# Streaming-encoder block on 8 cores: mean square and epsilon out of one ScalarE square over a padded row, and another order of the final norm and its stores

**Profiler page.** One profiled execution on the slowest core, in us unless ns is written; L12 is line 12 of the kernel. 1 busy time (PEld: TensorE's weight loads), 2 busy tenths in 40 slices (PEclk: granted clock), 3 DMA queues, 4 the chain that ended last, 5 costly groups with the idle time before them and its releaser, 6 DMA issues.

```text
span 406.1 us, 6186 instructions; the slowest of 8 cores (401.6 to 406.1 us)
## 1 busy us (share of the span) xinstructions
PE 391.7 (96%) x2381; PEld 338.3 (83%) x2381; DVE 258.1 (64%) x393; ACT 220.0 (54%) x350; POOL 24.6 (6%) x48
## 2 busy tenths in 40 slices
PE   6999799999989999999999999999999999999993
PEld 2789799999989989888888888888888888889982
DVE  2762789987888777667888654455455446446425
ACT  3664679877666567627555544345344444534304
POOL 0001210010120200200100000000000000000001
PEclk9999899999999999999999999999999999999998
DMA  6999465444553429243283965654655655552002
GB/s 192 285 267 261 146 213 162 151 156 158 190 186 144 156 56 330 82 151 109 56 311 103 343 213 167 208 193 169 204 178 190 196 179 195 179 189 99 2 0 103
DMA packets 21772, 69.77 MB, mean 172 GB/s; under 512 B 2800, under 2 KB 4080, under 8 KB 21744
## 3 DMA queue, kind: packets, MB, share of 16 engines
q1 hardware_dynamic: 21024, 68.33, 51.9%
q10 hardware_dynamic: 720, 1.05, 0.9%
HBM read 68.33 MB, written 1.05 MB: 171 GB/s over the span
## 4 chain that ended last, share of the span: by engine, by line
PE 85%; DMA 6%; SPq 3%; DVE 2%; issue 1%; ACT 1%; POOLq 0%; POOL 0%; DVEq 0%; ACTq 0%
PE bank L335 23%; PE bank L336 22%; PE bank L337 22%; DMA x_in<-in_x 3%; PE bank L761 3%; PE bank L762 3%; PE bank L763 3%; DMA stage<-in_w 3%; PE bank L1238 1%; PE bank L689 1%; SPq L448 1%; SPq L1324 1%; PE bank L587 1%; PE bank L786 1%; PE bank L854 1%
## 5 line engine op out<-in xcount | busy, mean ns | idle before, releaser
L312 DVE TENSOR_TENSOR w_lo<-stage,w_hi 128x1024 fp32r<-128x1024 f32 x48 | 58.7, 1225 | 49.7 <-ACT w_hi L303 49.5
L303 ACT ACTIVATE w_hi<-stage 128x1024 fp32r<-128x1024 f32 x48 | 50.7, 1060 | 64.8 <-PE bank L337 64.8
L335 PE MATMUL bank<-w_hi,xo_lo 128*128 128x512 f32 (+1 forms) x192 | 71.6, 373 | 2.3 <-DVE w_lo L330 1.9
L337 PE MATMUL bank<-w_hi,xo_hi 128*128 128x512 f32 (+1 forms) x192 | 70.6, 368 | 0.0
L336 PE MATMUL bank<-w_lo,xo_hi 128*128 128x512 f32 (+1 forms) x192 | 70.6, 368 | 0.0
L312 DVE TENSOR_TENSOR wkg_lo<-stage,wkg_hi 128x1024 fp32r<-128x1024 f32 x26 | 31.6, 1224 | 29.8 <-ACT wkg_hi L303 29.6
L335 PEld LDWEIGHTS bank<-w_hi,xo_lo 128*128 128x128 f32 x192 | 36.2, 188 | 10.3 <-DVE w_lo L330 3.4
L337 PEld LDWEIGHTS bank<-w_hi,xo_hi 128*128 128x128 f32 x192 | 36.2, 188 | 6.1
L303 ACT ACTIVATE wkg_hi<-stage 128x1024 fp32r<-128x1024 f32 x26 | 27.2, 1058 | 25.5 <-PE bank L337 25.5
L336 PEld LDWEIGHTS bank<-w_lo,xo_hi 128*128 128x128 f32 x192 | 36.2, 189 | 5.7
L335 PE MATMUL bank<-wkg_hi,xt_lo 128*128 128x272 f32 (+1 forms) x128 | 39.0, 305 | 0.0
(11 more groups left out here) (206 smaller groups left out, 756.4 us busy)
## 6 DMA issues: line engine op xcount, KB each, us to landing
stage<-in_w SPq DMA_DIRECT2D x86, 512.0 KB, 3.7
x_in<-in_x SPq DMA_DIRECT2D x16, 512.0 KB, 3.9
xt_in<-in_xt SPq DMA_DIRECT2D x14, 512.0 KB, 4.6
stage<-in_w ACTq DMA_DIRECT2D x4, 256.0 KB, 8.1
stage<-in_w SPq DMA_DIRECT2D x4, 256.0 KB, 9.2
x_own<-in_x SPq DMA_DIRECT2D x2, 512.0 KB, 9.8
out<-x_own SPq DMA_DIRECT2D x4, 256.0 KB, 2.1
stage<-in_w SPq DMA_DIRECT2D x2, 408.0 KB, 6.5
```

What stands on the lines that cost most here:

```text
L303: ins = nc.scalar.activation(hi, stage[n % STAGE][:, c], ACT.Copy)
L312: ins = nc.vector.tensor_tensor(lo, stage[n % STAGE][:, c], hi.bitcast(F32), ALU.subtract)
L335: nc.tensor.matmul(o, a_l, b_h, start=first, stop=False)
L337: return nc.tensor.matmul(o, a_h, b_h, start=False, stop=last)
```

**Starting point.**

| what | value |
|---|---|
| median of 3 runs | 406.55 us (404.81 to 420.62) |
| profiled execution, its own time | 408.07 us |
| its span on the slowest core (core 4) | 406.1 us |
| spans of the other cores | 401.6 to 403.8 us |
| busy: PE, DVE, ACT, POOL | 391.7, 258.1, 220.0, 24.6 us |
| chain that ended last: PE, DMA, SPq, DVE | 85%, 6%, 3%, 2% |
| last slice of 40 (10 us): PE, DVE, ACT busy, in tenths | 3, 5, 4 |

**Reference program.**

```python
def rms_norm(x, w):
    xf = x.astype(jnp.float32)
    y = xf * lax.rsqrt(jnp.mean(xf * xf, axis=-1, keepdims=True) + RMS_EPS)
    return (y * w.astype(jnp.float32)).astype(x.dtype)

def reference(...):
    ...
        hn = rms_norm(h, norm1_w[l])
        proj = hn @ w_in[l]                     # q, k, v of sliding-window attention; q, k, v, gates of gated linear attention
        ...
        mix = jnp.concatenate([swa_out.astype(hn.dtype), gla_out], axis=-1) @ w_out[l]
        h = h + mix
        hn2 = rms_norm(h, norm2_w[l])
        h = h + (jax.nn.silu(hn2 @ w_gate[l]) * (hn2 @ w_up[l])) @ w_down[l]
    return rms_norm(h[:, META_PAD + N_META:], final_norm_w)
```

**Modification.**

- The buffers x_own and x_in get a 1025th column beside each row of 1024. GpSimd sets it once to the square root of 1024 times epsilon. ScalarE's square is taken with a scale of 1024 to the power of -1/2, over 1025 columns in the first norm and over 512 and 513 columns in the two others, so that its running sum is mean square plus epsilon. Rows of tile 1 of both buffers, and the tensors behind them, begin at other addresses.
- First norm: GpSimd's multiply-and-add over the 128 x 1 sums is gone, the power stays.
- Second and last norm: VectorE adds the two halves in one instruction of 128 x 1 in place of two.
- The end: VectorE scales tile 0 half 0 between the two adds of tile 1. For tile 1, ScalarE now scales half 0 and VectorE half 1, where the multiplication by the weight and by the scale is one instruction. SyncE stores three pieces; ScalarE's own queue stores tile 1 half 0.

```diff
-        x_own = alloc("x_own", [P, OWN, D])
-        x_in = alloc("x_in", [P, 2, D])
+        own_pad = alloc("x_own", [P, OWN, D + 1])
+        in_pad = alloc("x_in", [P, 2, D + 1])
+        x_own, x_in = own_pad[:, :, 0:D], in_pad[:, :, 0:D]
...
-        ms = alloc("ms", [P, TILES])
...
-        state = alloc("state", [P, CHUNKS, 2, DV])
+        state_pad = alloc("state", [P, CHUNKS * 2 * DV + 1])
+        state = state_pad[:, 0:CHUNKS * 2 * DV].rearrange("p (c a v) -> p c a v", c=CHUNKS, a=2)
...
-        ms2 = alloc("ms2", [P, 2, OWN, 2])
+        ms2 = alloc("ms2", [P, 2, OWN])
...
-        junk = state[:].rearrange("p c a v -> p (c a v)")[:, 0:D]
+        junk = state_pad[:]
...
             if m > 0:
                 act.wait_ge(ss_ready, m)
-            src = x_own[:, m, :] if m < OWN else x_in[:, m % 2, :]
-            nc.scalar.activation(junk, src, ACT.Square, accum_out=ss[:, m:m + 1]).then_inc(ss_ready, 1)
+            else:
+                act.wait_ge(half_set, 3)
+            src = own_pad[:, m, :] if m < OWN else in_pad[:, m % 2, :]
+            nc.scalar.activation(junk, src, ACT.Square, scale=D ** -0.5, accum_out=ss[:, m:m + 1]).then_inc(ss_ready, 1)
 
         def norm1_rstd(pool, m):
             pool.wait_ge(ss_ready, m + 1)
-            nc.gpsimd.tensor_scalar(ms[:, m:m + 1], ss[:, m:m + 1], 1.0 / D, EPS, ALU.mult, ALU.add).then_inc(ms_ready, 1)
-            pool.wait_ge(ms_ready, m + 1)
-            nc.gpsimd.tensor_tensor(rstd[:, m:m + 1], ms[:, m:m + 1], neg_half[:, 0:1], ALU.pow).then_inc(rstd_ready, 1)
+            nc.gpsimd.tensor_tensor(rstd[:, m:m + 1], ss[:, m:m + 1], neg_half[:, 0:1], ALU.pow).then_inc(rstd_ready, 1)
 
...
-            nc.scalar.activation(junk[:, 0:HALF], x_own[:, t, half * HALF:(half + 1) * HALF], ACT.Square,
+            nc.scalar.activation(junk[:, 0:HALF + half], own_pad[:, t, half * HALF:(half + 1) * HALF + half], ACT.Square, scale=D ** -0.5,
                                  accum_out=ss2[:, turn, t, half:half + 1]).then_inc(ss2_ready, 1)
 
-        def h_mean(dve, turn, t, half):
-
-            n = 2 * OWN * turn + 2 * t + half
-            dve.wait_ge(ss2_ready, n + 1)
-            if half == 0:
-                nc.vector.tensor_scalar(ms2[:, turn, t, 0:1], ss2[:, turn, t, 0:1], 1.0 / D, EPS, ALU.mult,
-                                        ALU.add).then_inc(ms2_ready, 1)
-            else:
-                dve.wait_ge(ms2_ready, n)
-                nc.vector.scalar_tensor_tensor(out=ms2[:, turn, t, 1:2], in0=ss2[:, turn, t, 1:2], scalar=1.0 / D,
-                                               in1=ms2[:, turn, t, 0:1], op0=ALU.mult, op1=ALU.add).then_inc(ms2_ready, 1)
+        def h_mean(dve, turn, t):
+
+            dve.wait_ge(ss2_ready, 2 * (OWN * turn + t + 1))
+            nc.vector.tensor_scalar(ms2[:, turn, t:t + 1], ss2[:, turn, t, 1:2], ss2[:, turn, t, 0:1], None,
+                                    ALU.add).then_inc(ms2_ready, 1)
 
         def h_rstd(pool, turn, t):
-            pool.wait_ge(ms2_ready, 2 * OWN * turn + 2 * t + 2)
-            nc.gpsimd.tensor_tensor(rs2[:, turn, t:t + 1], ms2[:, turn, t, 1:2], neg_half[:, 0:1], ALU.pow).then_inc(rs2_ready, 1)
+            pool.wait_ge(ms2_ready, OWN * turn + t + 1)
+            nc.gpsimd.tensor_tensor(rs2[:, turn, t:t + 1], ms2[:, turn, t:t + 1], neg_half[:, 0:1], ALU.pow).then_inc(rs2_ready, 1)
...
-        def final_scale(eng, t, half):
-
-            c = slice(half * HALF, (half + 1) * HALF)
-            eng.wait_ge(fin_weighted, 2 * t + half + 1)
-            eng.wait_ge(rs2_ready, OWN + t + 1)
-            if half:
-                eng.wait_ge(ss2_ready, 2 * OWN + 2 * t + 2)
-                ins = nc.scalar.activation(x_own[:, t, c], hs[:, t, c], ACT.Copy, scale=rs2[:, 1, t:t + 1])
-            else:
-                ins = nc.vector.tensor_scalar(x_own[:, t, c], hs[:, t, c], rs2[:, 1, t:t + 1], None, ALU.mult)
-            ins.then_inc(fin_ready[half], 1)
+        def scale_weighted(dve):
+            c = slice(0, HALF)
+            dve.wait_ge(fin_weighted, 1)
+            dve.wait_ge(rs2_ready, OWN + 1)
+            nc.vector.tensor_scalar(x_own[:, 0, c], hs[:, 0, c], rs2[:, 1, 0:1], None, ALU.mult).then_inc(fin_ready, 1)
+
+        def scale_and_store(act, t):
+            c = slice(0, HALF) if t else slice(HALF, D)
+            act.wait_ge(fin_weighted, 3 if t else 2)
+            act.wait_ge(rs2_ready, OWN + t + 1)
+            act.wait_ge(ss2_ready, 2 * OWN + 2 * t + 2)
+            nc.scalar.activation(x_own[:, t, c], hs[:, t, c], ACT.Copy, scale=rs2[:, 1, t:t + 1]).then_inc(act_scaled, 1)
+            if t == OWN - 1:
+                act.wait_ge(act_scaled, OWN)
+                act.dma_start(out[t][:, c], x_own[:, t, c]).then_inc(stored, 16)
+
+        def scale_and_weight(dve):
+            c = slice(HALF, D)
+            dve.wait_ge(rs2_ready, 2 * OWN)
+            nc.vector.scalar_tensor_tensor(out=x_own[:, 1, c], in0=x_own[:, 1, c], scalar=rs2[:, 1, 1:2], in1=fwb[:, c],
+                                           op0=ALU.mult, op1=ALU.mult).then_inc(fin_ready, 1)
...
-                for t in range(OWN):
-                    for half in range(2):
-                        c = slice(half * HALF, (half + 1) * HALF)
-                        sp.wait_ge(fin_ready[half], t + 1)
-                        sp.dma_start(out[t][:, c], x_own[:, t, c]).then_inc(stored, 16)
+                for scaled, count, t, c in ((fin_ready, 1, 0, slice(0, HALF)), (act_scaled, 1, 0, slice(HALF, D)),
+                                            (fin_ready, 2, 1, slice(HALF, D))):
+                    sp.wait_ge(scaled, count)
+                    sp.dma_start(out[t][:, c], x_own[:, t, c]).then_inc(stored, 16)
...
-                for t in range(OWN):
-                    for half in range(2):
-                        h_squares(act, 1, t, half)
-                for t in range(OWN):
-                    final_scale(act, t, 1)
+                h_squares(act, 1, 0, 0)
+                h_squares(act, 1, 0, 1)
+                h_squares(act, 1, 1, 0)
+                h_squares(act, 1, 1, 1)
+                scale_and_store(act, 0)
+                scale_and_store(act, 1)
 
             @block.gpsimd
             def _(pool):
                 nc.gpsimd.memset(neg_half[:], -0.5).then_inc(half_set, 1)
+                for pad in (own_pad, in_pad):
+                    nc.gpsimd.memset(pad[:, :, D:D + 1], (EPS * D) ** 0.5).then_inc(half_set, 1)
...
-                h_mean(dve, 0, 0, 0)
-                h_mean(dve, 0, 0, 1)
+                h_mean(dve, 0, 0)
                 norm2(dve, 0)
                 units(N_FFN + 2)
                 residual(dve, 1, 0)
                 norm2_lo(dve, 0)
-                h_mean(dve, 0, 1, 0)
                 residual(dve, 1, 1)
                 units(N_FFN + 3)
-                h_mean(dve, 0, 1, 1)
+                h_mean(dve, 0, 1)
...
                     final_weight(dve, 0, half)
-                    h_mean(dve, 1, 0, half)
-                for half in range(2):
-                    final_add(dve, 1, half)
-                final_scale(dve, 0, 0)
-                for half in range(2):
-                    final_weight(dve, 1, half)
-                    h_mean(dve, 1, 1, half)
-                final_scale(dve, 1, 0)
+                h_mean(dve, 1, 0)
+                final_add(dve, 1, 0)
+                scale_weighted(dve)
+                final_add(dve, 1, 1)
+                final_weight(dve, 1, 0)
+                h_mean(dve, 1, 1)
+                scale_and_weight(dve)
```

More of the change, by code:

```diff
@@ L223, in build @@
         x_hi_ready, x_lo_ready = sem("x_hi_ready"), sem("x_lo_ready")
-        ss_ready, ms_ready, rstd_ready, meta_rstd = sem("ss_ready"), sem("ms_ready"), sem("rstd_ready"), sem("meta_rstd")
+        ss_ready, rstd_ready, meta_rstd = sem("ss_ready"), sem("rstd_ready"), sem("meta_rstd")
         half_set, ones_set, setup_done, sinks_ready = sem("half_set"), sem("ones_set"), sem("setup_done"), sem("sinks_ready")
@@ L257, in build @@
         down_done, fin_added, stored = sem("down_done"), sem("fin_added"), sem("stored")
-        fin_weighted, fin_ready = sem("fin_weighted"), [sem(f"fin_ready{half}") for half in range(2)]
+        fin_weighted, fin_ready, act_scaled = sem("fin_weighted"), sem("fin_ready"), sem("act_scaled")
         def last_use(g, i):
@@ L1791, in _ @@
                     nc.gpsimd.tensor_tensor(grs[:, c], gms[:, c], neg_half[:, c], ALU.pow).then_inc(grs_ready, 1)
-                for turn in range(2):
-                    for t in range(OWN):
-                        h_rstd(pool, turn, t)
+                h_rstd(pool, 0, 0)
+                h_rstd(pool, 0, 1)
+                h_rstd(pool, 1, 0)
+                h_rstd(pool, 1, 1)
             @block.vector
```

**Outcome.** Slower: a run takes 1.4% more time than it did.

The changed kernel is slower by 1.4%: the ratio of its time to that of the kernel before is 1.014 (95% interval 1.0086 to 1.0194); its fastest run took 409.46 us, that of the kernel before 404.81 us. The profiled execution took 412.41 us, with a span of 410.6 us on its slowest core. The median span over the cores is 407.2 us on die 0 and 406.6 us on die 1, where before it was 402.8 and 402.0. In some executions, whatever the kernel, the cores of one die take 4% longer or more at a lower granted clock; ratios here compare executions without this, and times from start to start are means over cores without it.

What follows compares the result with a forecast made beforehand. The prediction took TensorE to bound the kernel (391.7 of 406.1 us busy). With 0 from the first norm, about 0.2 us from the second and 0.5 to 0.8 at the end, it put about 0.8 in all: 405.6 us, range 403.8 to 407.4.

Steps and rivals of the forecast that it cites:

- TensorE bounds this kernel: Whole kernel: TensorE is busy for 391.7 of 406.1 us and sets the time.
- its work is untouched: TensorE's matmuls: unchanged, so the change can act only where TensorE waits or is done.
- A slower kernel: Loads of odd tiles' rows: those TensorE waits for cost 0.3 us each, ScalarE's store starts later; time near 408.5 us.
- The shorter first norm: First norm: one small GpSimd instruction per tile goes, but scales are mostly needed long after they are made; counted 0.
- the second norm: Second norm: one VectorE instruction less per tile in a stretch where TensorE waits; about 0.2 us in all.
- The end was to gain: After TensorE's last result: earlier mean and power, both halves scaled at once, stores on two queues; 0.5 to 0.8 us.
- ScalarE's last scaling: At the end: mean, power and hops let scaling begin at about 402.05 us, where it was 402.41.
- The last add: At the end: it stands behind tile 0's scaling and starts near 399.6 us, 0.35 later than before.
- the stores: Last two stores: leaving on two queues together brings the last issue forward by another 0.2 to 0.4 us.
- From there to the end of the span: After the last store's issue: landing stays at 2.1 us.

**Why the prediction was wrong.**

The forecast was 405.6 us, 0.2% less than before; the kernel became 1.4% slower. A matmul of this kernel has a stationary operand (128 x 128 activations), loaded into TensorE while the matmul before runs, and a moving operand (512 columns of weights), which streams through. The main cause of the 1.4%: the padding moved the stationary operands by 64 bytes against the moving ones, and that made each 512-column matmul hold TensorE for 233.3 ns instead of 227.3, about a thousand times per core. The kernel before with nothing but an unused tensor of 64 bytes per partition ahead of the stationary operands took 1.0127 times as long (1.0085 to 1.0168). The changed kernel with an unused tensor of 448 bytes there, which makes the move 512 bytes, took 0.9966 (0.9929 to 1.0003).

Step by step:

- "TensorE bounds this kernel", "and its work is untouched": the first half held (TensorE is busy for 397.8 of 410.6 us), the second is the step that failed. It put TensorE's own time at no change, and the last matmul began 5.2 us later. Its instructions are the same, but their operands' addresses are not. In a kernel where TensorE is busy for 96% of the span, 6 ns on a matmul that is run a thousand times is 6 us. The diff shows the larger buffers, but the prediction asked only what the moved rows do to the loads.
- A slower kernel, if it came, was to come from loads: rows of odd tiles, now 4100 bytes into their buffers, would load more slowly, and the time would be 408.5 us. The kernel did end slower, but for another reason, and that such a time was named is luck. Loads of x_in landed after 3.7 to 4.7 us (medians of the eight cores) where it was 3.7 to 4.8, and with these same rows and the distance of 512 bytes the kernel was not slower than before.
- The shorter first norm was to be worth nothing: that held at the end. GpSimd's step from the end of ScalarE's sum to the finished scale of tile 2 fell from 0.91 to 0.63 us on core 0. With the pace restored the kernel was 0.7 us ahead at 54 us and no longer at 82 us, and the last matmul started at 395.3 us, with 395.0 before.
- About 0.2 us was to come from the second norm: not there. On core 0, tile 0, the power began 0.27 us after ScalarE's sum before and 0.33 after. Before, the mean of the first half was made while ScalarE still squared the second, so one instruction less on VectorE shortened nothing, and the one that is left took 0.21 instead of 0.16 us.
- The end was to gain 0.5 to 0.8 us, because the mean no longer stands behind a weight multiplication, both halves are scaled at once, and the last two stores leave on two queues. The gain is 0.60 us in the changed kernel and 0.47 us with the distance of 512 bytes (mean of the cores), but two terms missed in opposite directions, and that the sum fits is in part luck. From the start of the last matmul to ScalarE's last scaling it was 3.55 us and is 2.90: 0.65 us gained, where 0.36 was forecast. The last add starts only 0.07 us later (0.43 and 0.50 us after the last matmul), where 0.35 was forecast. To the end of the last store's issue it was 4.90 us and is 4.01, so the stores gave another 0.24 us, within the 0.2 to 0.4 forecast. From there to the end of the span it was 2.54 us and is 2.83, where no change was forecast. The last two stores are now issued 0.02 us apart and were 0.38 apart before; that this is why they take longer to finish is not shown.

The traces show that the moving operand's stream and the next weight load overlap: a weight load of 0.19 us lies within each 0.23 us. The Trainium skill, "TensorE: Matmul & The Clock Gate", section "Step-by-step: what each phase is for", says that streaming and weight loading have independent read ports of SBUF, so that loading the next weights doesn't take read bandwidth from the running matmul. The trace agrees on the overlap. But a matmul with a load beside it took 5 to 6 ns more when the two operands were 32, 64 or 128 bytes off a multiple of 256, and the same time as before when both moved together. So where the two lie does matter to the pace, and here the measurement decides. Whether it is read bandwidth that is lost, no run shows.

What stays open: why the distance matters. That the two read streams meet in some part of the memory is a guess; the runs show only the dependence on the distance. Matmuls of 256 and 272 columns do not follow the same rule. Those of 272 columns took 124.8 to 125.2 ns where the distance is an odd multiple of 64 bytes and 126.6 to 127.2 ns where it is a multiple of 128, in the kernels before and after, the other way round than at 512 columns. Those of 256 columns in the state update took 116.1 and 114.7 ns in two kernels in which both of their operands lie at the same addresses. So it may be an interplay with the timing of the next load rather than a plain penalty; no run tests that. The 0.3% of the change by itself (0.9966) has an interval that reaches 1.0003, and in that layout the state update's matmuls are still slower than before (119.8 ns, was 115.9); only the gain at the end is shown by the traces.

**What to carry to other kernels.**

A change of one tensor's size is a change of the address of everything that is allocated behind it; in a kernel bound by TensorE, compare the start-to-start time of the matmuls before and after, and if it differs with the clock granted in full and no wait, try an unused tensor as padding before looking at the instructions. Here a multiple of 256 bytes between the moving operand and the stationary operand loaded beside it was the fast case for 512 columns of fp32r; pad rows to such a size, or put the padded tensors last. (fp32r is the type that the kernel gives to the high and low parts.) A comparison of two kernels whose layouts differ should be made at the same distances between the operands, or it may measure the layout.

**What the runs showed of the hardware.**

I had not expected that operand addresses act on TensorE's pace at all. Mean from start to start of 512-column fp32r matmuls, each with a weight load of 128 x 128 beside it, over the cores at a granted clock of 0.98 and above:

| distance of stationary from moving operand, modulo 256 bytes | kernel | ns | time against the kernel before |
|---|---|---|---|
| 0 | before | 227.3 | 1 |
| 0 | before, both operands moved by 64 bytes | 227.3 | 1.000 (0.9977 to 1.0023) |
| 32 | before, stationary moved by 32 bytes | 233.2 | none; 412.49 us in the profiled execution |
| 64 | before, stationary moved by 64 bytes | 233.3 | 1.0127 (1.0085 to 1.0168) |
| 64 | changed | 233.3 | 1.014 (1.0086 to 1.0194) |
| 128 | changed, stationary at 128 bytes | 232.5 | none; cores at full clock as in the changed kernel |
| 0 | changed, stationary at 256 bytes | 227.4 | 0.9997 (0.9959 to 1.0036) |
| 0 | changed, stationary at 512 bytes | 227.4 | 0.9966 (0.9929 to 1.0003) |

It is a step and not a slope: 32 bytes off cost as much as 64, and 128 only 0.8 ns less.
